# First two retention units projected in halves of the contraction, between the modulation chunks

### What is the reference?

```python
def adaln(c, w, b):
    mod = jax.nn.silu(c) @ w + b
    shift, scale, gate = jnp.split(mod, 3, axis=-1)
    return shift[:, None, :], scale[:, None, :], gate[:, None, :]
...
def retention_mixer(h, s0, w_in, gn_g, w_out):
    B, T, _ = h.shape
    proj = h @ w_in
    q, k, v, g = jnp.split(proj, [RET_QK, 2 * RET_QK, 2 * RET_QK + RET_V], axis=-1)
...
    o, s_fin = retention(q, k, v, s0)
    o = head_layernorm(o.transpose(0, 2, 1, 3), gn_g).reshape(B, T, RET_V)
    return (o * jax.nn.silu(g)) @ w_out, s_fin
...
def reference(...):
    yp, ys = x_prompt, x_sample
...
    for layer in range(DEPTH):
        sh_p, sc_p, gt_p = adaln(c_prompt, w_ada[layer], b_ada[layer])
        sh_s, sc_s, gt_s = adaln(c_sample, w_ada[layer], b_ada[layer])
        hp = rmsnorm(yp, norm_g[layer]) * (1.0 + sc_p) + sh_p
        hs = rmsnorm(ys, norm_g[layer]) * (1.0 + sc_s) + sh_s
        if layer % N_MIXERS == 0:
            op, sp = retention_mixer(hp, s0, w_ret_in[j], ret_gn_g[j], w_ret_out[j])
            os_, ss = retention_mixer(hs, state_ret[j], w_ret_in[j], ret_gn_g[j], w_ret_out[j])
...
        else:
            op, kpn, vpn = moba_mixer(hp, None, None, 0, ...)
            os_, ksn, vsn = moba_mixer(hs, k_past, v_past, past_len, ...)
...
        yp = yp + gt_p * op
        ys = ys + gt_s * os_
```

### What does the change do?

The stream of units now begins c0, c1, first half of ("ret", 0, 0), first half of ("ret", 0, 1), c2, c3, and then the two remaining halves ("rest"), which land in the same slots under the same landing counts. TensorE multiplies the first halves (contraction steps 0 to 3) between the chunks c1 and c2, c2 and c3, and behind c3, and the second halves after that; the high weights of the two units lie in the two halves of the buffer that held one unit. The filler products around c2 and c3 go, some behind c1 come in. VectorE makes the sample rows of h in two halves. GpSimd's instructions ahead of its low weights, the wait for the turned chunk c3 (`("mT", 0, ADA_FIRST[-1])`) and the load of the gains, are as they were.

```diff
@@ -120,9 +120,10 @@
-    units = [("ada", 0, c) for c in ADA_FIRST]
+    units = [("ada", 0, c) for c in ADA_FIRST[:2]] + [("ret", 0, 0), ("ret", 0, 1)]
+    units += [("ada", 0, c) for c in ADA_FIRST[2:]] + [("rest", 0, 0), ("rest", 0, 1)]
     for h in range(RH):
-        units += [("ret", h, 0), ("ret", h, 1), ("ret", h, 2), ("ada", 1, ADA_FIRST[h])]
+        units += [("ret", h, b) for b in range(3) if h or b == 2] + [("ada", 1, ADA_FIRST[h])]
         units += [("ada",) + x for x in ADA_AT.get(h, ())]
@@ -146,7 +147,9 @@
     for n, (kind, a, b) in enumerate(units):
-        if kind == "k":
+        if n < 8:
+            out.append(((2, 3), (0, 1))[n // 2 % 2][n % 2])
+        elif kind == "k":
             out.append(K_SLOTS[a] + b)
@@ -155,7 +158,7 @@
         else:
-            out.append(n % RING)
+            out.append((n + 2) % RING)
     return out
...
@@ -515,6 +528,21 @@
                           ALU.subtract).then_inc(there, 1)
+        def first_low_weights(eng, tensor_tensor, b, half):
+            if half:
+                wait_full(eng, ("part", "ret", 0, b))
+            else:
+                eng.wait_ge(first_rows, b + 1)
+            slot = slot_of[unit_at[("ret", 0, b)]]
+            for k in range(4 * half, 4 * half + 4):
+                if k % 2 == 0:
+                    eng.wait_ge(high_ready, 4 * half + 2 * b + k % 4 // 2 + 1)
+                tensor_tensor(w_low[:, slot, k, :], ring[:, slot, k * CH:(k + 1) * CH],
+                              w_high[0][:, 4 * b + k % 4, :].bitcast(F32),
+                              ALU.subtract).then_inc(low_ready[LOW_BY[("ret", 0, b)]], 1)
...
@@ -592,7 +620,9 @@
                 earlier = [m for m in range(n) if slot_of[m] == slot_of[n]]
-                if earlier:
+                if kind == "rest":
+                    pass
+                elif earlier:
                     released(earlier[-1])
@@ -606,20 +636,21 @@
                     sp.wait_ge(k_out, 48)
-                slot, got = slots[slot_of[n]], landed[slot_of[n]]
+                slot, got = slots[slot_of[n]], landed[landed_on[n]]
                 w = slot.rearrange("p (k n) -> p k n", k=KT)
...
                     sp.dma_start(w, src[:, :, b * CH:(b + 1) * CH]).then_inc(got, 16)
-                elif kind == "ret":
+                elif kind in ("ret", "rest"):
                     src = t["w_ret_in"][0].rearrange("(k p) n -> p k n", p=P)
+                    ks = slice(KT // 2, KT) if kind == "rest" else slice(0, KT // 2) if a == 0 and b < 2 else slice(0, KT)
                     if b == 0:
-                        sp.dma_start(w[:, :, 0:DK], src[:, :, a * DK:(a + 1) * DK]).then_inc(got, 16)
+                        sp.dma_start(w[:, ks, 0:DK], src[:, ks, a * DK:(a + 1) * DK]).then_inc(got, 16)
                         at = RH * DK + a * DK
-                        sp.dma_start(w[:, :, DK:2 * DK], src[:, :, at:at + DK]).then_inc(got, 16)
+                        sp.dma_start(w[:, ks, DK:2 * DK], src[:, ks, at:at + DK]).then_inc(got, 16)
                     else:
                         at = 2 * RH * DK + (b - 1) * RH * DV + a * DV
-                        sp.dma_start(w, src[:, :, at:at + DV]).then_inc(got, 16)
+                        sp.dma_start(w[:, ks, :], src[:, ks, at:at + DV]).then_inc(got, 16)
                 elif kind == "state":
...
@@ -804,11 +833,56 @@
+            first_o = {}
+            def first_samples(b, half):
+                w = wait_unit(pe, (("ret", "rest")[half], 0, b)).rearrange("p (k n) -> p k n", k=KT)
+                label = ("part", "ret", 0, b)
+                o = bank[plan[label][0]] if half else open_bank(label)
+                for k in range(4 * half, 4 * half + 4):
+                    g = 32 * (k % 4)
+                    last = pe.matmul(o[g:g + 32, :], hT[:, k, NP:ROWS], w[:, k, :], start=half == 0, stop=half == 1)
+                if half:
+                    sealed(last, label)
+                else:
+                    last.then_inc(first_rows, 1)
+            def first_high(b, half):
+                if not half:
+                    first_o[b] = [open_bank(("row", "ret", 0, b, i)) for i in range(2)]
+                for i in range(2):
+                    pe.wait_ge(h_low_ready, 2 * half + i + 1)
+                    for k in range(4 * half, 4 * half + 4):
+                        if k % 2 == 0:
+                            pe.wait_ge(high_ready, 4 * half + 2 * b + k % 4 // 2 + 1)
+                        for n, x_part in enumerate((h_high, h_low[0])):
+                            pe.matmul(first_o[b][i][:, :], x_part[:, k, i * P:(i + 1) * P],
+                                      w_high[0][:, 4 * b + k % 4, :], start=k == 0 and n == 0, stop=False)
+            def first_low(b, half):
+                unit = ("ret", 0, b)
+                low = w_low[:, slot_of[unit_at[unit]]]
+                for k in range(4 * half, 4 * half + 4):
+                    pe.wait_ge(low_ready[LOW_BY[unit]], k + 1)
+                    for i in range(2):
+                        last = pe.matmul(first_o[b][i][:, :], h_high[:, k, i * P:(i + 1) * P], low[:, k, :],
+                                         start=False, stop=k == KT - 1)
+                        if k == KT - 1:
+                            sealed(last, ("row", "ret", 0, b, i))
+                        elif i == 1 and k % 2:
+                            last.then_inc(high_used, 1)
             def first_of_layer(tag, unit, between_tiles, ahead_of_low):
                 n, m = split_at(unit)
-                high, low = w_high[1], w_low[:, unit_at[unit] % RING]
+                high, low = w_high[1], w_low[:, slot_of[unit_at[unit]]]
                 o = []
...
@@ -936,28 +1004,42 @@
+            c = ADA_FIRST
             keep_busy(bank[3], 12)
-            ada_part(0, ADA_FIRST[0])
+            ada_part(0, c[0])
             keep_busy(bank[3], 4)
             pe.wait_ge(sums_ready, 1)
-            part_turned(0, ADA_FIRST[0])
+            part_turned(0, c[0])
             for n in range(2):
                 x_turned(0, n, 0)
-            ada_part(0, ADA_FIRST[1])
+            x_turned(0, 2, 0)
+            ada_part(0, c[1])
+            keep_busy(bank[3], 4)
+            part_turned(0, c[1])
+            keep_busy(bank[3], 6)
+            pe.wait_ge(sample_h, 1)
+            first_samples(0, 0)
+            first_samples(1, 0)
+            first_high(0, 0)
+            ada_part(0, c[2])
+            first_high(1, 0)
+            part_turned(0, c[2])
+            ada_part(0, c[3])
             x_turned(0, 0, 1)
-            part_turned(0, ADA_FIRST[1])
+            part_turned(0, c[3])
+            first_low(0, 0)
             x_turned(0, 1, 1)
-            ada_part(0, ADA_FIRST[2])
-            x_turned(0, 2, 0)
-            part_turned(0, ADA_FIRST[2])
-            keep_busy(bank[4], 3)
-            ada_part(0, ADA_FIRST[3])
-            keep_busy(bank[4], 3)
-            part_turned(0, ADA_FIRST[3])
-            keep_busy(bank[4], 5)
-            pe.wait_ge(sample_h, 1)
+            first_low(1, 0)
+            pe.wait_ge(sample_h, 2)
+            first_samples(0, 1)
+            first_samples(1, 1)
+            first_high(0, 1)
+            first_low(0, 1)
+            add_groups(("ret", 0, 0))
+            first_high(1, 1)
+            first_low(1, 1)
+            add_groups(("ret", 0, 1))
@@ -978,9 +1060,9 @@
             for h in range(RH):
-                project_parts(("ret", h, 0), ("ret", h, 0), new_of_head_before if h else None, None if h else h_there)
-                project_parts(("ret", h, 1), ("ret", h, 1))
                 if h:
+                    project_parts(("ret", h, 0), ("ret", h, 0), new_of_head_before)
+                    project_parts(("ret", h, 1), ("ret", h, 1))
                     turn_y(h - 1)
...
@@ -1351,6 +1433,11 @@
                             pass
+                        elif u == ("ret", 0, 2):
+                            if i % 2 == 0:
+                                act.wait_ge(high_used, 5 + i // 2)
+                            else:
+                                wait_full(act, ("row", "ret", 0, i // 2, 1))
                         elif i < 3:
@@ -1359,6 +1446,16 @@
                                          w[:, 2 * i * CH:(2 * i + 2) * CH], ACT.Copy).then_inc(high_ready, 1)
+            def first_high_weights(b, i):
+                w = wait_unit(act, (("ret", "rest")[i // 2], 0, b))
+                if i >= 2:
+                    act.wait_ge(high_used, 2 * b + i % 2 + 1)
+                at = 4 * b + 2 * (i % 2)
+                nc.scalar.activation(w_high[0][:, at:at + 2, :].rearrange("p a b -> p (a b)"),
+                                     w[:, 2 * i * CH:(2 * i + 2) * CH], ACT.Copy).then_inc(high_ready, 1)
@@ -1377,23 +1474,29 @@
             copy_part(("ada", 0, ADA_FIRST[1]))
+            first_high_weights(0, 0)
+            first_high_weights(0, 1)
+            h_rounded(0, 0, 0, 0)
+            first_high_weights(1, 0)
```

(110 more changed lines are left out.)

### What does the profiler show before the change?

One profiled execution on the slowest core, in us unless ns is written; L12 is line 12 of the kernel. 1 busy time (PEld: TensorE's weight loads), 2 busy tenths in 40 slices (PEclk: granted clock), 3 DMA queues, 4 the chain that ended last, 5 costly groups with the idle time before them and its releaser, 6 DMA issues. The chain is left out here.

```text
span 663.5 us, 11322 instructions
## 1 busy us (share of the span) xinstructions
PE 619.0 (93%) x4307; PEld 383.2 (58%) x4307; DVE 373.7 (56%) x718; ACT 231.5 (35%) x475; POOL 223.6 (34%) x239
## 2 busy tenths in 40 slices
PE   6999999999999999998999999999999988659996
PEld 5676647664766476643467756677744555344441
DVE  3343847474747474726553733345797974783822
ACT  4255232623262326214142615555134246231010
POOL 0060218021802180214075248999910012020000
PEclk9899999999999999998999999999999999798998
DMA  8997376777687769794796563454999999999982
GB/s 297 379 389 283 127 254 218 285 289 254 221 302 271 251 215 325 257 382 186 279 329 233 200 203 126 146 194 131 392 368 406 410 408 405 410 399 409 401 349 87
DMA packets 82193, 190.28 MB, mean 287 GB/s; under 512 B 4119, under 2 KB 12583, under 8 KB 82012
## 3 DMA queue, kind: packets, MB, share of 16 engines
q1 hardware_dynamic: 80484, 183.70, 74.9%
q0 software_dynamic: 1120, 4.46, 1.9%
q10 hardware_dynamic: 536, 1.41, 0.6%
HBM read 167.14 MB, written 22.41 MB: 286 GB/s over the span
## 5 line engine op out<-in xcount | busy, mean ns | idle before, releaser
L533 POOL TENSOR_TENSOR weights_low<-ring,weights_high 128x512 fp32r<-128x512 f32 x96 | 123.9, 1330 | 81.4 <-PE bank L780 45.3
L1360 ACT ACTIVATE weights_high<-ring 128x1024 fp32r<-128x1024 f32 x84 | 86.6, 1055 | 103.7 <-PE bank L799 75.5
L791 PE MATMUL bank<-weights_high,h_high 128*128 128x512 f32 x272 | 109.2, 401 | 0.0
L791 PE MATMUL bank<-weights_high,h_low 128*128 128x512 f32 x272 | 106.9, 393 | 0.0
L799 PE MATMUL bank<-weights_low,h_high 128*128 128x512 f32 x272 | 82.5, 401 | 1.2 <-DVE weights_low L533 0.9
L791 PEld LDWEIGHTS bank<-weights_high,h_high 128*128 128x128 f32 x272 | 51.1, 188 | 25.5 <-issue 14.3
L533 DVE TENSOR_TENSOR weights_low<-ring,weights_high 128x512 fp32r<-128x512 f32 x72 | 44.8, 687 | 28.3 <-PE bank L780 16.9
L799 PEld LDWEIGHTS bank<-weights_low,h_high 128*128 128x128 f32 x272 | 49.9, 188 | 14.9 <-DVE weights_low L533 3.9
L791 PEld LDWEIGHTS bank<-weights_high,h_low 128*128 128x128 f32 x272 | 51.1, 188 | 11.1
L1675 POOL TENSOR_TENSOR keys_by_sequence<-key_parts,consts 128x2048 fp32r<-128x2048 f32 x4 | 15.1, 3764 | 111.0 <-DVE key_parts L1973 111.0
L1939 DVE SCALAR_TENSOR_TENSOR ring<-ring,bank 128x512 f32<-128x512 f32 x64 | 41.8, 685 | 17.8 <-PE bank L971 16.9
(11 more groups left out here) (257 smaller groups left out, 1011.8 us busy)
## 6 DMA issues: line engine op xcount, KB each, us to landing
ring<-in_w_ada SPq DMA_DIRECT2D x12, 2048.0 KB, 13.5
ring<-in_cache_k SPq DMA_DIRECT2D x40, 512.0 KB, 8.7
ring<-in_cache_v SPq DMA_DIRECT2D x40, 512.0 KB, 10.0
ring<-in_w_ret_in SPq DMA_DIRECT2D x8, 2048.0 KB, 11.4
ring<-in_state_ret SPq DMA_DIRECT2D x32, 512.0 KB, 9.5
out_state_sample<-ring SPq DMA_DIRECT2D x32, 512.0 KB, 6.1
ring<-in_w_moba_in SPq DMA_DIRECT2D x8, 2048.0 KB, 9.0
arena<-in_cache_k SPq DMA_DIRECT2D x24, 512.0 KB, 10.9
```

The lines of the kernel that those rows point to most:

```text
L533: tensor_tensor(w_low[:, slot, k, :], ring[:, slot, k * CH:(k + 1) * CH], high[:, k, :].bitcast(F32), ALU.subtract).then_inc(low_ready[LOW ...
L791: pe.matmul(o[i][:, :], xs[p][i][:, k, :], high[:, k, :], start=k == 0 and p == 0, stop=False)
L1360: nc.scalar.activation(w_high[u[0] == "moba"][:, 2 * i:2 * i + 2, :].rearrange("p a b -> p (a b)"), w[:, 2 * i * CH:(2 * i + 2) * CH], ACT ...
```

### What were the times without the change?

| | before |
|---|---|
| median of 3 runs | 662.84 us |
| lowest and highest of the 3 | 662.42 and 663.81 us |
| span of the profiled execution | 663.5 us |
| TensorE busy | 619.0 us (93%) |
| VectorE, ScalarE, GpSimd busy | 373.7, 231.5, 223.6 us |
| data moved | 190.28 MB, mean 287 GB/s |

### Did it help?

Change in run time: +1.0%.

The changed kernel takes 669.2 us (median of 6 runs, 666.26 to 672.29) against 662.53 us for the kernel before on the same chip: 1.010 times as long, 95% interval 1.0075 to 1.0126, or 6.7 us slower. Measured once more on another chip it took 667.67 us against 662.83: 1.0078, interval 1.0043 to 1.0112, or 4.8 us slower. The forecast was 666.0 us, with 661.8 to 668.8 as its range: the right side, too small a step.

The account below looks back on a forecast made before the run. One chain through TensorE was taken to bound the kernel until 66 us. From 662.8 us, a net 2.2 us later (2.1 gained, some 4.5 lost to GpSimd) plus 1.5 of low clock gave about 666.3; predicted 666.0, range 661.8 to 668.8.

Parts of the forecast that it names:

- The work gains 2.1 us: Up to the second unit's end: interleaved work ends at 63.9 us, not 66.0, a gain of 2.1 us.
- 660.8 us for a kernel that isn't held: Strongest other side: an earlier turn or faster tiles keep low weights from holding TensorE; full 2.1 us gained; faster 0.19.
- GpSimd's tiles end near 51.1 us and TensorE loses some 4.5 us: First unit's low weights: turn ends near 45 us, four tiles at 1.37 us each follow; TensorE loses some 4.5 us.
- One more spell of low clock, 1.5 us: After TensorE's idle stretch waiting for GpSimd's low weights: one more spell of low clock, about 1.5 us.
- 35.1 us of work, from 27.3 us: TensorE's samples, 96 products, group adding, two chunks and turns: 35.1 us from about 27.3 us, ending at 62.4 us.
- A shift reaches the end unchanged: Stages after 66 us take their ring slots from TensorE's chain, so a shift there should reach the end unchanged.

### Why the direction was right and the step too small

**The main cause.** In the changed kernel GpSimd makes the low weights of the first unit behind a wait for the last turned modulation chunk and a load of the gains; the wait was there before, when it cost nothing, but now TensorE wants those weights as soon as that chunk is turned. Measured on one chip, the changed kernel took 667.67 us, and with GpSimd's low weights moved ahead of that wait (and behind VectorE's low halves of h) 662.51 us, the kernel before 662.83. Between those two traces TensorE's path from the start of the last turned chunk to the second sample products is 11.63 and 5.63 us long. The hold thus costs 6.0 us on TensorE and 5.2 us in the median, as much as the whole loss against the kernel before on that chip (4.8 us).

**"The work gains 2.1 us": the step that failed.** The sum took 2.1 us off for the interleaving itself, the first halves of the two units multiplied between the modulation chunks, before it put the hold on top, and said 660.8 us for a kernel that isn't held. With the hold gone the kernel measured 662.51 us against 662.83 for the one before (ratio 1.0001, interval 0.9973 to 1.0030), with GpSimd's low weights started earlier still 664.09 against 663.36 (0.9983 to 1.0053), and with filler products besides 664.77 against 663.36 (0.9990 to 1.0045). A gain of 2.1 us would be a ratio of 0.9968, outside all three intervals, the first one narrowly; the largest gain measured is 0.3 us. Without the 2.1 us the sum would have come to 668.6 us, between the two medians of the changed kernel, 667.67 and 669.2. Whether the interleaving gains anything less than that stays open. What became of the 2.1 us is known in part:

- Between the second unit and the turning TensorE waits 1.37 us for VectorE, which copies the v rows out of the banks at that point. The kernel before has a wait of 1.10 us within the turning, and the changed one 0.44 us there, so about 0.7 us more were left out of the sum.
- The rest is argued, not tested. The 66.0 us that the sum was held against come from a trace with 6.8 us at the low level up to there, worth up to 3.4 us, while the changed kernel's work was priced at the full clock. That trace was also of a slow execution: its span is 663.5 us, and in all other runs on record the time is at least 1.73 us above the span, so it took some 665.2 us or more by this estimate, against a median of 662.84. In the traces the unit behind the turning, the gate's, does start 2.4 us earlier with the hold gone (66.29 us against 68.68), but that trace has no low clock up to there and is of a run of 659.33 us, 3.2 us under its median.

**"GpSimd's tiles end near 51.1 us and TensorE loses some 4.5 us": right in kind, short in size.** I had the wait and its end at the turn near 45 us; a tile took 1.24 us and not 1.37. In the trace that had no low clock before 31 us the turn ended at 44.7 us and the tiles at 50.8 us, and the loss was 5.3 us at TensorE, beside 0.7 us more in a turning at the low clock.

**"One more spell of low clock, 1.5 us": the spell was there, the earlier one had no term.** All four traces in which TensorE waits for GpSimd have some 6.6 us at the low level (6.58 to 6.72) from that wait on, and none of the three traces of the changed kernel without the wait has any from 31 to 66 us. Wait and spell together made the path from the last turned chunk to the second sample products 6.0 to 7.2 us longer (11.63 to 12.80 us against 5.62 or 5.63), where the forecast had 4.5 and 1.5: 6.0 us, right within this spread. What it had no term for is the early low clock. In the first trace of the changed kernel the low level also held through the turning of the x rows and the second chunk, and the first sample products started at 31.11 us; the same program in another execution had none of it before 31 us and started them at 26.84 us. Up to 66 us that first trace has 16.9 us at the low level, against 6.8 us before; half of the time there at most is lost, so about 5 us more at most. Single runs of the unchanged edit lie between 665.94 and 672.29 us, and they go with the clock: the three runs with a mean granted clock of 0.973 or 0.974 took 670.34 to 672.29 us, the five with 0.981 or more 665.94 to 667.34 us. The two medians, 6.7 and 4.8 us slower than before, differ by no more than such spells can make. One fixed number for them left the range too narrow: the median of 669.2 us fell 0.4 us above its end at 668.8. The Trainium skill, TensorE: Matmul & The Clock Gate, section "What's actually happening", says that how many products of one kernel run cold differs from run to run; the two traces agree, with 10.2 us and none at the low level between 14 and 31 us.

**"35.1 us of work, from 27.3 us": right.** With GpSimd out of the way and no low clock, the work from the first sample products to the end of the second unit ran from 26.17 to 62.85 us. Less the 1.70 us of waiting for the low half of h (I had put 1.5) this is 35.0 us. The sum behind it has two slips that change nothing of this: 63.9 and 4.5 make 68.4 us and not 68.2, and 662.8, 2.2 and 1.5 make 666.5 and not 666.3.

**"A shift reaches the end unchanged": right for the shift, but the end differs by execution.** The 9.35 us at 90 us were still 9.35 us at 290 us. From there low clock in the kernel before, near 305 us and towards the end, brought the two traces to 5.1 us at the end of their spans. What is left behind the start of the gate unit was 590.5 to 596.3 us in all eight traces, with no relation to the edit. A difference of a few us between two single spans therefore says little of an edit; the medians do.

### What carries over to other kernels?

When work is pulled forward on one engine, follow each helper engine's queue from its top: an old wait that was harmless, because the helper's work was wanted after it anyway, becomes the limit once the consumer moves ahead of it. Price the stall together with the half-rate spell that an idle TensorE brings, and give that spell a range and not a number. Hold a forecast against a trace of a typical execution, or a small gain is only the low clock of the one that was read. If a trace shows a late start under the same program, take a second trace before calling it an effect of the edit.

### What did the runs show of the hardware?

VectorE and GpSimd held each other up more than expected. In the changed kernel one small VectorE addition with both inputs in SBUF took 5.54 us, while GpSimd made its four tiles from 50.08 to 55.05 us; the same addition for the first half of the contraction took 0.29 us. The four traces with this overlap have 5.54 or 5.55 us, the three without it 0.29 us:

```profile
30.55 0.29 DVE L1980 TENSOR_TENSOR h_turned<-h_turned,small 128x128 f32<-128x128 f32 x1
...
49.66 5.54 DVE L1980 TENSOR_TENSOR h_turned<-h_turned,small 128x128 f32<-128x128 f32 x1
55.13 1.36 DVE L1951 TENSOR_SCALAR arena<-bank,small 128x128 f32<-128x128 f32 x4
```

It didn't set the path here, since the sample rows it made were wanted at 60.49 us only. In the kernel whose GpSimd makes its first low weights as early as it can, the two low halves of h took 3.25 us beside GpSimd, against 1.30 us alone, and there TensorE did wait 0.87 us longer. The scaling out of PSUM (L1951) took 1.37 us for four beside GpSimd in that same trace, as alone:

```profile
28.04 1.37 DVE L1951 TENSOR_SCALAR arena<-bank,small 128x128 f32<-128x128 f32 x4 [0.15 <-DVE arena L1951]
28.05 5.90 POOL L543 TENSOR_TENSOR weights_low<-ring,weights_high 128x512 fp32r<-128x512 f32 x4 [25.89 <-PE bank L846]
29.55 3.25 DVE L1962 TENSOR_TENSOR h_low<-arena,h_high 128x512 fp32r<-128x512 f32 x2
```

The Trainium skill, SBUF — State Buffer, section "Who interferes with whom", says that a VectorE instruction with two SBUF inputs contends with a GpSimd instruction that reads SBUF, and that one with at most one SBUF input outside the two-port modes doesn't; these rows agree.

A low clock followed TensorE's wait of 2.42 us for GpSimd in each of four traces, with some 6.6 us at the low level, and in none of the three without that wait is there any from 31 to 66 us. Shorter waits were not tied to it in each execution: behind the one of 1.15 to 1.51 us at about 16 us the same TensorE program spent 10.2, 3.4, 0 and 0 us at the low level between 14 and 31 us in four traces.
